# A decode step's expert stage: sorted rows gathered by computed row numbers instead of scattered and read back

### What does this kernel compute?

```python
g_idx = jnp.argmax(g_logits, axis=-1)                      # one group of four for each token
e_logits = jnp.take_along_axis(e_logits.reshape(N, 4, 8), g_idx[:, None, None], axis=1)[:, 0]
top_p, top_i = lax.top_k(jax.nn.softmax(e_logits, axis=-1), 2)
expert_id = g_idx[:, None] * 8 + top_i                     # two experts for each token
...
order = jnp.argsort(flat_e)                                # 640 assignments, sorted by expert
rows = ... h[tok_sorted] ...
y = (silu(xb @ w1[e]) * (xb @ w3[e])) @ w2[e]              # w1, w3: 1024 x 256, w2: 256 x 1024
out[tok] += y * weight
```

### Which lines change?

The rows `h_tok` are written to `scr_h` in token order by three plain DMAs, one for each tile as it is ready. VectorE splits each assignment's place into a tile number and a place in the tile, makes a one-hot matrix of the latter (`at_col`, 128 x 6 x 128), and six matmuls sum token numbers through it into `row_tok`, the token of each sorted row. GpSimd gathers the five tiles of sorted rows with five indirect DMAs, each with a semaphore of its own, and TensorE transposes each tile as it comes in. Routing uses masks on the 32 expert logits in place of a lookup in the group, and fewer, wider instructions and rank matmuls. The order of the token transposes changes (the prompt's rows of `x`, then all rows of `h`, then the sample's rows of `x`). The tables for overflow blocks are made after the sorted rows' copies. Expert 5's weights are asked for when all gathers have landed; expert 4's, as before, after the transposes.

The core of the diff (declarations and constants left out):

```diff
...
@@ -455,15 +471,13 @@
             load_expert(3, 3, exp_in[3])
 
             sp.wait_ge(S["htok_tp"], 12)
+            for src, base in rows_in:
+                sp.wait_ge(src, base + 16)
             sp.dma_start(w1_of[ES + 1], w1[0, ES + 1].rearrange("(p k) n -> p k n", p=P)).then_inc(exp_in[ES + 1], 16)
             sp.dma_start(w3_of[ES + 1], w3[0, ES + 1].rearrange("(p k) n -> p k n", p=P)).then_inc(exp_in[ES + 1], 16)
             for f in range(FC):
                 sp.dma_start(w2_rows[ES + 1][f], w2[0, ES + 1, f * P:(f + 1) * P, :]).then_inc(exp_in[ES + 1], 16)
 
-            sp.wait_ge(S["h_out"], 16 * 6)
-            hv = scr_h.rearrange("(j p) d -> p j d", p=P)
-            sp.dma_start(h_rows[:, 0:2], hv[:, 0:2]).then_inc(S["h_in0"], 16)
-            sp.dma_start(h_rows[:, 2:], hv[:, 2:]).then_inc(S["h_in1"], 16)
             sp.wait_ge(S["sort_tp"], 2 * (ASSIGN // P))
             sp.dma_start(w1_of[ES], w1[0, ES].rearrange("(p k) n -> p k n", p=P)).then_inc(exp_in[ES], 16)
             sp.dma_start(w3_of[ES], w3[0, ES].rearrange("(p k) n -> p k n", p=P)).then_inc(exp_in[ES], 16)
...
@@ -601,15 +615,19 @@
                 load_values(p)
 
 
-            pool.wait_ge(S["htok_ev"], 12)
-            for a in range(2):
-                pool.wait_ge(S["slot"], a + 1)
-                for t, (_, n) in enumerate(TILES):
-                    pool.indirect_dma_start(scr_h, bass.IndirectOffsetOnAxis(slotu[0:n, 3 * a + t:3 * a + t + 1], 0),
-                                            h_tok[0:n, t, :], None).then_inc(S["h_out"], 16)
+            pool.wait_ge(S["ssq2"], 2)
+            pool.dma_start(back_no, consts[:, NCONST + NEARLY:]).then_inc(small_in, 16)
+            for t, (t0, n) in enumerate(TILES):
+                pool.wait_ge(S["htok_ev"], 6 + 2 * t)
+                pool.dma_start(scr_h[t0:t0 + n, :], h_tok[0:n, t, :]).then_inc(S["h_out"], 16)
+            pool.wait_ge(S["idx"], 1)
+            pool.wait_ge(S["h_out"], 16 * 3)
+            for j in range(NJ):
+                pool.indirect_dma_start(h_rows[:, j, :], None, scr_h, bass.IndirectOffsetOnAxis(row_tok[:, j:j + 1], 0)
+                                        ).then_inc(rows_in[j][0], 16)
             pool.wait_ge(S["sorted_a"], ASSIGN // P)
             pool.wait_ge(S["sorted_v"], ASSIGN // P)
-            pool.wait_ge(S["tabs"], 2)
+            pool.wait_ge(S["tabs"], 1)
 
             def block_columns(e, par, first=False):
                 r = pool.value_load(start_i[0:1, bass.ds(e, 1)], min_val=0, max_val=ASSIGN)
...
@@ -625,7 +643,6 @@
                                         None, bounds_check=2 * ASSIGN - 1, oob_is_err=False
                                         ).then_inc(S[f"y_dma{e % 2}"], 16)
 
-            pool.wait_ge(c_in, 48)
             for e in range(NE):
                 block_columns(e, e % 2, e < 2)
                 if e >= 3:
...
@@ -1326,51 +1344,54 @@
             link(tt(hT[:, :, NP:], xT[:, :, NP:], rstd[:, NP:].unsqueeze(1).broadcast_to([P, KC, NS]), ALU.mult))
             modulate_sample(hT, MOD_SCALE2, MOD_SHIFT2).then_inc(S["h2_normed"], 1)
 
+            link(nc.vector.memset(lg, 0.0))
+            link(nc.vector.memset(ones32, 1.0))
+            nc.vector.memset(eps_col, EPS)
             v.wait_ge(S["r_mm"], 1)
-            nc.vector.memset(rt[:, 0:72], NEG)
-            link(nc.vector.memset(lg, 0.0))
             for t, (_, n) in enumerate(TILES):
                 link(tt(lg[0:n, t, :], ps[1 + t][0:n, 0:36], brow[0:n, :], ALU.add))
-            link(nc.vector.tensor_copy(g8[:, :, 0:NG], lg[:, :, 0:NG]))
+            link(nc.vector.tensor_reduce(gmax, lg[:, :, 0:NG], AX.X, ALU.max))
+            link(tt(gtop, lg[:, :, 0:NG], gmax.unsqueeze(2).broadcast_to([P, 3, NG]), ALU.is_equal))
+            tt(gex, lg[:, :, 0:NG], gmax.unsqueeze(2).broadcast_to([P, 3, NG]), ALU.subtract
+               ).then_inc(S["lg_ready"], 1)
+            link(stt(gval, gtop, -float(NE), const("iota32")[:, 0:NG].unsqueeze(1).broadcast_to([P, 3, NG]),
+                     ALU.mult, ALU.add))
+            link(nc.vector.tensor_reduce(gmin, gval, AX.X, ALU.min))
+            link(tt(gout, gval, gmin.unsqueeze(2).broadcast_to([P, 3, NG]), ALU.not_equal))
+            link(stt(sel_e.rearrange("p t (g e) -> p t g e", g=NG), gout.unsqueeze(3).broadcast_to([P, 3, NG, EPG]),
+                     NEG, lg[:, :, NG:].rearrange("p t (g e) -> p t g e", g=NG), ALU.mult, ALU.add))
             for t in range(3):
-                link(nc.vector.max(gm8[:, t, :], g8[:, t, :]))
-                link(nc.vector.max_index(gi8[:, t, :], gm8[:, t, :], g8[:, t, :]))
-            link(nc.vector.tensor_copy(gidf, gi8[:]))
-            tt(gex, lg[:, :, 0:NG], gm8[:, :, 0:1].broadcast_to([P, 3, NG]), ALU.subtract).then_inc(S["lg_ready"], 1)
-            link(tt(goh, const("iota32")[:, 0:NG].unsqueeze(1).broadcast_to([P, 3, NG]),
-                    gidf[:, :, 0:1].broadcast_to([P, 3, NG]), ALU.is_equal))
-            for t in range(3):
-                link(tt(sel_e[:, t, :].rearrange("p (g e) -> p g e", g=NG),
-                        lg[:, t, NG:].rearrange("p (g e) -> p g e", g=NG),
-                        goh[:, t, :].unsqueeze(2).broadcast_to([P, NG, EPG]), ALU.mult))
-            link(nc.vector.tensor_reduce(e8, sel_e.rearrange("p t (g e) -> p t e g", g=NG), AX.X, ALU.add))
-            for t in range(3):
-                link(nc.vector.max(em8[:, t, :], e8[:, t, :]))
-                link(nc.vector.max_index(ei8[:, t, :], em8[:, t, :], e8[:, t, :]))
-            link(nc.vector.tensor_copy(eidf, ei8[:]))
+                link(nc.vector.max(em8[:, t, :], sel_e[:, t, :]))
+                link(nc.vector.max_index(ei8[:, t, :], em8[:, t, :], sel_e[:, t, :]))
             tt(tex.unsqueeze(2), em8[:, :, 1:2], em8[:, :, 0:1], ALU.subtract).then_inc(S["lg_ready"], 1)
-            for a in range(2):
-                link(stt(ids[:, a, :].unsqueeze(2), gidf[:, :, 0:1], float(EPG), eidf[:, :, a:a + 1],
-                         ALU.mult, ALU.add))
-                link(tt(A[:, a], const("iota32").unsqueeze(1).broadcast_to([P, 3, NE]),
-                        ids[:, a, :].unsqueeze(2).broadcast_to([P, 3, NE]), ALU.is_equal))
+            link(nc.vector.tensor_copy(ids, ei8[:, :, 0:2].rearrange("p t a -> p a t")))
+            link(tt(A.rearrange("p a t n -> p (a t) n"), const("iota32").unsqueeze(1).broadcast_to([P, 6, NE]),
+                    ids.rearrange("p a t -> p (a t)").unsqueeze(2).broadcast_to([P, 6, NE]), ALU.is_equal))
             link(nc.vector.memset(A[NS:, :, 2, :], 0.0))
             tt(Asum, A[:, 0], A[:, 1], ALU.add).then_inc(S["sel_rdy"], 1)
 
-            link(nc.vector.memset(ones32, 1.0))
-            nc.vector.memset(eps_col, EPS)
             v.wait_ge(S["rank_mm"], 1)
-            link(nc.vector.tensor_copy(rank, ps[2][:, 0:96].rearrange("p (t n) -> p t n", t=3)))
+            rank_ps = ps[2][:, 0:96].rearrange("p (t n) -> p t n", t=3)
+            link(nc.vector.tensor_tensor_scan(start, ones32, ps[2][:, 96:128], 0.0, ALU.mult, ALU.add))
+            link(tt(start, start, ps[2][:, 96:128], ALU.subtract))
+            link(tt(place_m, rank_ps, start.unsqueeze(1).broadcast_to([P, 3, NE]), ALU.add))
+            link(stt(tmp6.rearrange("p (a t) n -> p a t n", a=2), A, 1.0 / P,
+                     place_m.unsqueeze(1).broadcast_to([P, 2, 3, NE]), ALU.mult, ALU.mult))
+            link(nc.vector.tensor_reduce(frac, tmp6, AX.X, ALU.add))
+            link(tt(past, frac.unsqueeze(2).broadcast_to([P, 6, NJ + 1]),
+                    const("iota32")[:, 0:NJ + 1].unsqueeze(1).broadcast_to([P, 6, NJ + 1]), ALU.is_ge))
+            link(nc.vector.tensor_reduce(whole, past, AX.X, ALU.add))
+            link(tt(in_tile, past[:, :, 0:NJ], past[:, :, 1:NJ + 1], ALU.subtract))
+            link(tt(frac, frac, whole, ALU.subtract))
+            v.wait_ge(small_in, 16 * 7)
+            tt(tok_in.rearrange("p (a t) j -> p a t j", a=2), in_tile.rearrange("p (a t) j -> p a t j", a=2),
+               const("tok_no").unsqueeze(1).unsqueeze(3).broadcast_to([P, 2, 3, NJ]), ALU.mult)
+            tt(at_col, back_no.unsqueeze(1).broadcast_to([P, 6, P]),
+               frac.unsqueeze(2).broadcast_to([P, 6, P]), ALU.is_equal).then_inc(S["slot"], 1)
+            link(nc.vector.tensor_copy(rank, rank_ps))
             link(nc.vector.tensor_copy(cnt, ps[2][:, 96:128]))
-            link(nc.vector.tensor_tensor_scan(start, ones32, cnt, 0.0, ALU.mult, ALU.add))
-            link(tt(start, start, cnt, ALU.subtract))
-
-            link(tt(place_m, rank, start.unsqueeze(1).broadcast_to([P, 3, NE]), ALU.add))
-            for a in range(2):
-                link(tt(tmp3, A[:, a], place_m, ALU.mult))
-                link(nc.vector.tensor_reduce(slots[:, a, :], tmp3, AX.X, ALU.add))
-                nc.vector.tensor_copy(slotu[:, 3 * a:3 * a + 3], slots[:, a, :]
-                                      ).then_inc(S["slot"], 1)
+            v.wait_ge(S["idx_mm"], 1)
```

(86 more changed lines are left out.)

### Where does the old version spend its time?

One profiled execution on the slowest core, in us unless ns is written; L12 is line 12 of the kernel. 1 busy time (PEld: TensorE's weight loads), 2 busy tenths in 40 slices (PEclk: granted clock), 3 DMA queues, 4 the chain that ended last, 5 costly groups with the idle time before them and its releaser, 6 DMA issues.

```text
span 744.9 us, 11404 instructions
## 1 busy us (share of the span) xinstructions
PE 602.4 (81%) x4472; PEld 380.4 (51%) x4472; DVE 307.7 (41%) x781; ACT 187.7 (25%) x480; POOL 143.9 (19%) x179
## 2 busy tenths in 40 slices
PE   4879998998778999889899994498888868868710
PEld 2456554654565666566648793454444434434300
DVE  1322310204865455665533267344443342332317
ACT  1202000100854445444431142111111111111114
POOL 3030300222002234444200003022222212221140
PEclk9989999999889999999999985699999999999965
DMA  9999866974506699999978069579999999999643
GB/s 304 409 375 324 278 260 258 355 303 174 242 1 230 228 399 386 421 406 386 394 318 339 0 242 381 203 308 420 414 415 418 417 417 418 415 416 417 261 132 92
DMA packets 48891, 234.10 MB, mean 314 GB/s; under 512 B 6540, under 2 KB 6716, under 8 KB 32332
## 3 DMA queue, kind: packets, MB, share of 16 engines
q1 hardware_dynamic: 30666, 147.11, 49.5%
q0 software_dynamic: 15344, 79.96, 28.2%
q10 hardware_dynamic: 2834, 6.39, 2.4%
HBM read 221.29 MB, written 17.91 MB: 321 GB/s over the span
## 4 chain that ended last, share of the span: by engine, by line
PE 43%; DMA 24%; SPq 14%; DVE 9%; issue 3%; ACT 3%; POOL 2%; ACTq 1%; POOLq 0%; DVEq 0%
DMA ring<-cache_moba_k,v_row 11%; PE ps L1634 8%; PE ps L1927 8%; PE ps L1842 5%; SPq L476 4%; SPq L477 4%; PE ps L1746 4%; DMA ring<-w_in 4%; PE ps L1643 4%; DMA ring<-w 3%; SPq L479 3%; DMA ring<-w_ada 2%; DVE work L1427 2%; PE ps L1531 2%; SPq L482 2%
## 5 line engine op out<-in xcount | busy, mean ns | idle before, releaser
L1927 PE MATMUL ps<-ring,work 128*64 128x256 f32 x704 | 85.6, 399 | 12.5 <-DMA ring<-w 9.5
L1634 PE MATMUL ps<-xh,ring 128*128 128x320 f32 x256 | 72.3, 441 | 6.2 <-DMA ring<-w_in 6.2
L1927 PEld LDWEIGHTS ps<-ring,work 128*64 128x64 f32 x704 | 52.5, 143 | 39.3 <-issue 12.0
L1427 DVE TENSOR_SCALAR work<-work 128x128 f32<-128x128 f32 x32 | 15.7, 490 | 136.5 <-ACT work L884 136.5
L1746 PE MATMUL ps<-cst,ring 128*128 128x128 f32 x512 | 60.9, 279 | 10.6 <-DMA ring<-cache_moba_k,v_row 4.8
L1746 PEld LDWEIGHTS ps<-cst,ring 128*128 128x128 f32 x512 | 57.3, 143 | 15.8 <-DMA ring<-cache_moba_k,v_row 6.0
L1634 PEld LDWEIGHTS ps<-xh,ring 128*128 128x128 f32 x256 | 48.9, 194 | 27.9 <-DMA ring<-w_in 6.4
L1206 DVE COPY work<-ps 128x512 f32<-128x512 f32 x64 | 44.2, 691 | 24.8 <-PE ps L1746 24.8
L624 POOL DMA_INDIRECT scr_y<-work,y_row x32 | 31.5, 984 | 113.6 <-DVE work L1438 100.7
L788 ACT COPY work<-ps 128x512 f32<-128x512 f32 x64 | 37.4, 588 | 37.6 <-PE ps L1746 37.4
L1936 PE MATMUL ps<-ring,work 128*64 128x512 f32 x176 | 41.6, 593 | 0.7 <-ACT work L888 0.7
(11 more groups left out here) (377 smaller groups left out, 921.0 us busy)
## 6 DMA issues: line engine op xcount, KB each, us to landing
ring<-w SPq DMA_DIRECT2D x66, 1024.0 KB, 20.9
ring<-w_ada SPq DMA_DIRECT2D x4, 4096.0 KB, 13.8
work<-w SPq DMA_DIRECT2D x15, 1024.0 KB, 21.8
xh<-w SPq DMA_DIRECT2D x10, 1024.0 KB, 21.2
ring<-w_ada SPq DMA_DIRECT2D x4, 2048.0 KB, 13.7
ring<-w_in SPq DMA_DIRECT2D x2, 4096.0 KB, 34.3
ring<-w_in SPq DMA_DIRECT2D x2, 2048.0 KB, 27.4
ring<-w_out SPq DMA_DIRECT2D x1, 4096.0 KB, 18.0
```

Of the source, the lines that this page charges most:

```text
L1427: steps = [lambda: ts(s, s, 1.0, None, ALU.add), lambda: nc.vector.reciprocal(s, s), lambda: tt(s, s, a, ALU.mult), lambda: tt(hid[:, par, ...
L1634: last = mm(ps[r % 4][:, 0:NT], wv[:, k, col:col + P], hT[:, k, :], start=(k == 0), stop=(k == KC - 1))
L1927: last = mm(o, h_cur[:, par, c, :], w[:, c, f], start=(c == 0), stop=(c == KC - 1))
```

### What were the times without the change?

| | before |
|---|---|
| time, median of 3 runs | 748.77 us (745.66 to 751.75) |
| the profiled execution's own time | 746.79 us |
| its span in the profile | 744.9 us |
| TensorE matmul (PE) busy | 602.4 us, 81% |
| VectorE (DVE) busy | 307.7 us, 41% |
| ScalarE (ACT) busy | 187.7 us, 25% |
| GpSimd (POOL) busy | 143.9 us, 19% |
| moved by DMA | 234.10 MB, mean 314 GB/s |
| chain that ended last, by engine | PE 43%, DMA 24%, SP's queue 14%, DVE 9% |

### What happened to the run time?

Run time went down by 1.3%.

| | before | after |
|---|---|---|
| time, median of 4 runs each, same chip | 748.03 us (745.66 to 751.75) | 736.60 us (733.71 to 739.09) |
| the profiled execution's own time | 746.79 us | 733.71 us |
| its span | 744.9 us | 731.8 us |
| moved by DMA | 234.10 MB, mean 314 GB/s | 232.86 MB, mean 318 GB/s |

The ratio is 0.9871 with a 95% interval of 0.9828 to 0.9913: 1.3% faster.

What follows compares the result with a forecast made beforehand. Weight transfers at 416 GB/s were taken to bound the expert stage: 28 experts x 7.56 = 211.7 us from 468.4 end at 680.1, against 689.6 before, 9.5 us less; predicted 739 us, range 732 to 746.

Steps and rivals of the forecast that it cites:

- The bound: the weight stream at 416 GB/s: Expert stage, from about 500 us until the last weights land: bound by weight transfers at 416 GB/s, 7.56 us per expert.
- The sum: Weight stream: before, 27 experts from 481.05 plus 4.4 us lost, 689.6; after, 28 experts from 468.4, 680.1; 9.5 us less.
- What starts the stream: Expert weights after the change: the stream of 28 experts follows once the gathers are in at 468.4 us.
- no gap: Weight stream after: slot 0 comes free while experts 5 and 4 still load, so the earlier 4.4 us loss vanishes.
- the place free about 10 us sooner: Slot 0, the first expert's weight place: free about 10 us sooner, with the reload gone and transposes run as tiles land.
- Putting expert 5 later: Weights behind the gathers: 28 experts follow instead of 27, 211.7 us of transfers instead of 204.1.
- The routing merges save a few steps, the index matmuls give most of it back.: Routing before the gathers: merges save a few VectorE steps, one-hot columns and six index matmuls return most; indices at 456.
- The way to a slower kernel: h write crawls until 462, gathers need 20 us, to 482; stream ends at 693.7, kernel about 753 us; slower 0.06.
- pace of 1.1 us for each: Five gathers on GpSimd: issued at the scatters' 1.1 us each by 461.5, landing 6.89 us later at 468.4.

### Why was the prediction right?

**The main cause.** The change makes the kernel 1.3% faster (748.03 to 736.60 us, ratio 0.9871) because the sorted rows come into the core's memory 8.2 us earlier, counted from the request for expert 0's weights, as are all points in time up to 330 us in this section (78.6 against 86.8 us). From the first indirect DMA to the rows it took 19.5 us as a scatter of 10.8 us and a reload of 8.7 us, and takes 11.7 us as a gather. A gather is no faster than a scatter; what is gained is the reload, and 2.9 us of transposes, which now run while later tiles land (they end 1.1 us after the rows, in place of 4.0). So the first expert starts earlier, its weights' place is free 9.4 us earlier (93.8 against 103.2 us), and TensorE's last matmul ends 9.4 us earlier (311.0 against 320.4 us). (Of the 11.1 us by which the transposes end earlier, 1.5 went to slower matmuls of the first two experts, 8.68 us for 7.13.) The other 3.7 us between the two profiled spans (13.1 us) are 2.6 us of chance ahead of the expert weights and 1.1 us behind the last matmul. Chance it is, since in a second trace of the same changed kernel the request for expert 0 came at 392.03 us, later than the 390.24 us of before.

**How much of it the gathers bring.** Pairs of runs that differ by the gathers alone, with what belongs to them (the write in token order, the row numbers, the order of the transposes, the tables made later), give about half. With the old routing and expert 5's weights asked for late on both sides, the last matmul's end went from 320.2 to 315.8 us and the ratio to the kernel before from 0.9999 to 0.9935; with the merged routing and expert 5 early on both sides, from 320.9 to 316.0 us and from 1.0021 to 0.9934. The rest needs both other parts beside the gathers: there the late request is worth 5.0 us (316.0 to 311.0) and the merged routing 5.5 us (315.8 to 310.2), while each alone under the scatters moved the end by less than 1 us. Those two together under the scatters were not tried, and so stand as a rival for that half. As an estimate from the rows, scatters that start at 63.2 us, take 10.5 us and are read back in 8.7 us would have the rows in at 82.4 us, where the gathers with the old routing had them at 82.0; so they might reach that half without any gather, which no run shows.

**The bound: the weight stream at 416 GB/s.** Right. With 3.15 MB more put on the wire behind the gathers the kernel took 745.54 us, where 0.9871 of the kernel before on that chip is 735.2 us, and the last matmul came 8.1 us later (319.1 against 311.0), near the 7.56 us that 3.15 MB need at that rate; a stage bound by its engines would not have moved.

**The sum: 27 experts and a gap of 4.4 us before, 28 experts without a gap after, 9.5 us less.** Right in the difference, and term by term: the first weight request behind the rows (expert 4's before, expert 5's after) came 12.2 us earlier (78.6 for 90.8 us; the forecast has 12.7), and from it to the last matmul took 2.9 us longer (232.5 for 229.6 us; the forecast has 3.2). Expert 30's weights let TensorE go on at 694.27 us before and at 682.27 us after, 12.0 us, of which 2.6 us are that chance, so 9.4 us. Wrong in its absolute ends: the forecast had the stream end at 680.1 us, and expert 31's weights, the last, ended TensorE's wait only at 690.1 us. For the kernel before, the 694.2 us that its 689.6 us seemed near is the landing of expert 30's weights, with expert 31's still to come. The sum left out the results' stores, which share the wire through the whole stage: GpSimd's queue moved 2.3 MB before and 2.5 MB after between 480 and 700 us, 5.6 and 6.0 us at 416 GB/s. What else holds up the last loads stays open. Both kernels bear it, so it cancelled.

**What starts the stream.** The prediction let it start after the gathers. That is one of two limits, and the later one rules: expert 6 cannot be asked for before the first expert's place is free, and experts 5 and 4 take 15.1 us of wire after the gathers. In the kernel before the first limit ruled: 217.2 us from that place's freeing to the last matmul. In the changed kernel the two nearly meet: 217.2 and 218.6 us from the freeing, 232.5 and 232.3 us from expert 5's request, in its two traces. That the prediction's "no gap" came true is this near meeting. The forecast's own numbers leave no margin for it either (the place free about 10 us sooner, at some 483.5 us, and both loads landed at 468.4 + 15.1 = 483.5 us), so in that part it had luck. Taken alone, fewer bytes behind the gathers are worth nothing: with expert 5 asked for early again the wire fell to 9 GB/s between 485 and 490 us.

**Putting expert 5 later, which the prediction counted as 7.56 us more wire behind the rows.** It is more than a cost that the closed gap pays. With the gathers, but expert 5 early, the kernel took 739.52 us on a chip where the kernel before took 744.83 (0.9934): the write of the rows met expert 5's load, and the first gather started 5.2 us later than in the changed kernel. The two ratios' intervals just touch (0.9911 to 0.9957 against 0.9828 to 0.9913); the last matmul's end, 316.0 against 311.0 us, parts them. In the kernel before, the late request alone gave 0.9999. In what was run it earns its part only with the gathers.

**"The routing merges save a few steps, the index matmuls give most of it back."** Right as a sum: the first gather starts 0.4 us earlier than the first scatter did. But the saving is needed: with the old routing put back under the gathers the kernel took 741.63 us where the changed one took 736.91 us, and the gather started 3.2 us later (the ratios' intervals overlap, 0.9897 to 0.9973 against 0.9834 to 0.9909; the last matmul's end, 315.8 against 310.2 us, parts them). In the kernel before, the merged routing alone gave 1.0021: the scatters started 4.1 us earlier and took 15.5 us in place of 10.8 us, probably because more of expert 5's load still ran beside them. The Trainium skill says in "DMA: Bandwidth & Descriptors", section "Issuing engines are not separate DMA queues", that transfers started by different engines run on the same 16 DMA engines and interleave; these scatters on GpSimd's queue, at 15.5 us beside loads on SyncE's and 10.5 us without them, agree.

**The way to a slower kernel, a write that crawls until 462 us and gathers of 20 us.** It did not come. The last gather landed 6.6 us behind its issue (459.62 to 466.22), where the prediction had 6.89, and all five took 11.0 to 11.8 us in four traces with expert 5 late. The prediction's pace of 1.1 us for each is misread: the six scatters start 6.32 us apart from first to last, which is 1.26 us each over five steps, and the gathers keep the same pace. It cost nothing, since five gathers have only four such steps (5.1 us; the forecast has 5.5). So the rows, forecast 78.2 us after expert 0's request, came at 78.6. A write that crawls is real, though: with expert 5 asked for early the first gather waited for it until 72.1 us, where the forecast's 462 us would be 71.8; the gathers did not take 20 us, and the kernel took 739.52 us, not 753.

Not tried either: the gathers with the old routing and an early expert 5, which would have them quite alone.

### What carries over to other kernels?

Where a weight stream has a limited number of places, two times set its start: when the first place comes free, and when the loads already asked for have landed; find which is later before you move a load. Take a trip through DRAM out of the path (scatter and read back becomes write early and gather), and look whether an early load shares the wire with it: the same load moved later was worth nothing in the old order and about 0.6% in the new one. A part that gives nothing alone may be worth as much as the main one beside it, so measure parts in pairs.

### What did the runs show of the hardware?

- Gathering 640 rows of 4 KB by five indirect DMAs took 11.0 to 11.8 us from the first issue, and scattering them by six took 10.5 us with the load of expert 5 out of the way: GpSimd issues one about every 1.26 us; the last gather landed 5.9 to 6.7 us behind its issue, the last scatter 4.2 to 4.5 us (9.2 us when the scatters started 4.1 us earlier beside expert 5's load). The Trainium skill gives in "DMA: Bandwidth & Descriptors", section "Anatomy of one DMA — SWDGE (gpsimd) path", a fit of 2.0 us plus the bytes at 436 GB/s; for 2.62 MB as one transfer that is an estimate of 8.0 us, below what was measured for five.
- The first two experts' 64 matmuls took 7.13 us in five of the eight traces and 8.7 to 8.8 us in the other three. In the changed kernel's first trace, where they took 8.68 us, the granted clock was 0.68 (a mix of the 1.2 and 2.4 GHz levels) from 470 to 475 us, after 5 us in which TensorE was busy for 2.27 us; in its second, with 7.13 us, it was 1.00 (2.4 GHz) from 470 to 480 us, and TensorE had been busy for 4.84 of the 5 us ahead. The last matmul's ends lie only 0.8 us apart in these two (311.0 and 310.2 us), as the wire set the start in the second: 232.3 us from expert 5's request, against 232.5 us in the first.
